# Start of a fused layer kernel: small loads issued from ScalarE's queue, own tokens first on SyncE's, and another count of dummy matrix products

## The edit

ScalarE issues the transfers of `vt`, `ident` and the two copies of the halo, ahead of its first computation; it also takes over the wait for the halo's rows to be zero. SyncE's first transfer is then the own tokens, followed by the window matrix and the stream. The dummy products are 17 before the transposes of the own tokens and 18 behind them, where they were 28 and 11.

```diff
-WARM_UP = 28
-WARM_TOKENS = 11
+WARM_UP = 17
+WARM_TOKENS = 18
@@ sync engine
-            sp.dma_start(vt[:], k.vt).then_inc(vt_in, 16)
-            sp.dma_start(ident[:], k.ident).then_inc(const_in, 16)
             for p in PIECES:
                 if p == ("scale", 0):
                     sp.dma_start(xa[:, 0:D], k.xk[0][:, 0:D]).then_inc(x_in[0], 16)
-                    sp.wait_ge(xh_zero, 1)
-                    for r in (0, LO_ROWS):
-                        sp.dma_start(xh[r:r + 2 * HALO, :], k.xh).then_inc(halo_in, 16)
                     sp.dma_start(win8[:], k.win).then_inc(win_in, 16)
@@ scalar engine
+            act.dma_start(vt[:], k.vt).then_inc(vt_in, 16)
+            act.dma_start(ident[:], k.ident).then_inc(const_in, 16)
+            act.wait_ge(xh_zero, 1)
+            for r in (0, LO_ROWS):
+                act.dma_start(xh[r:r + 2 * HALO, :], k.xh).then_inc(halo_in, 16)
             act.wait_ge(vt_in, 16)
             nc.scalar.activation(th_c[:].rearrange("p a j -> p j a"),
```

## What the kernel has to compute

```python
shift, scale, gate = ada_params(c, ada_w[l], ada_b[l])          # silu(c) @ W_ada + b_ada
hx = rms_norm(x, norm_g[l]) * (1.0 + scale[:, None]) + shift[:, None]
hc = rms_norm(ctx, norm_g[l]) * (1.0 + scale_c) + shift_c
ux, gpx, qax, kvax, gmx, mpx, mmx = split_in(hx @ w_in[l])
...                                                             # latent attention, 16 heads, keys of x and ctx
attn_x = block_attention(qn_x, qr_x, kn, kr, v)
pool_x = pool_mix(ux, w_pool[l], pool_scale[l])                 # window sums (2, 4, 8, 16) over tokens
x = x + gate[:, None] * merge_branches(pool_x, gpx, attn_x, gmx, mpx, mmx, ...)
return rms_norm(x, final_g)
```

## Where the time went without the edit

| | |
|---|---|
| time, median of 3 runs | 329.78 us (329.05 to 329.84) |
| profiled execution, its own time | 329.03 us |
| span of the slowest core in it | 327.2 us (all cores 322.1 to 327.2) |
| busy: PE, DVE, ACT, POOL | 95%, 64%, 56%, 43% |
| chain that ended last, by engine | PE 76%; DVE 11%; DMA 5%; ACT 4%; issue 3% |
| from issue to landing: `ident` (64 KB), `vt` (21.5 KB), `xh` (64 KB) | 3.6, 1.6, 6.4 us |

### Profiler output for the unedited kernel

One profiled execution on the slowest core, in us unless ns is written; L12 is line 12 of the kernel. 1 busy time (PEld: TensorE's weight loads), 2 busy tenths in 40 slices (PEclk: granted clock), 3 DMA queues, 4 the chain that ended last, 5 costly groups with the idle time before them and its releaser, 6 DMA issues.

```text
span 327.2 us, 4958 instructions; the slowest of 8 cores (322.1 to 327.2 us)
## 1 busy us (share of the span) xinstructions
PE 311.4 (95%) x1940; PEld 268.3 (82%) x1940; DVE 208.1 (64%) x301; ACT 183.2 (56%) x253; POOL 142.0 (43%) x116
## 2 busy tenths in 40 slices
PE   8998999999989998999999999999999899789992
PEld 8867899889678786897898898888988789677782
DVE  1655766756772369557457556547179597678985
ACT  3735766605378283756646566575362853946543
POOL 2100996008306256614614624542560795087700
PEclk9999999999999999999999999999999999799998
DMA  5999999946993999684675756738726959483921
GB/s 130 316 342 324 345 322 347 336 153 186 273 293 100 279 305 279 190 217 141 190 217 153 209 184 197 210 107 229 213 104 197 291 179 322 137 260 126 300 87 64
DMA packets 11896, 72.51 MB, mean 222 GB/s; under 512 B 1600, under 2 KB 1856, under 8 KB 3808
## 3 DMA queue, kind: packets, MB, share of 16 engines
q1 hardware_dynamic: 11728, 71.92, 71.4%
q10 hardware_dynamic: 144, 0.26, 0.2%
HBM read 71.65 MB, written 0.52 MB: 221 GB/s over the span
## 4 chain that ended last, share of the span: by engine, by line
PE 76%; DVE 11%; DMA 5%; ACT 4%; issue 3%; SPq 0%; ACTq 0%; DVEq 0%
PE psW L261 7%; PE psW L262 7%; PE psW L263 7%; PE psT L1400 7%; PE psW L1476 4%; PE psW L1560 4%; DVE wlo L595 3%; PE psO L263 3%; PE psO L262 3%; PE psO L261 3%; DMA wraw<-in_stream 2%; PE psS L1667 2%; PE psS L1665 2%; PE psS L1663 2%; PE psS L1664 2%
## 5 line engine op out<-in xcount | busy, mean ns | idle before, releaser
L595 POOL TENSOR_TENSOR wlo<-wraw,whi 128x512 fp32r<-128x512 f32 x76 | 106.2, 1432 | 119.6 <-ACT whi L718 119.6
L718 ACT ACTIVATE whi<-wraw 128x2048 fp32r<-128x2048 f32 x36 | 68.7, 1914 | 14.0 <-DMA wraw<-in_stream 11.8
L595 DVE TENSOR_TENSOR wlo<-wraw,whi 128x2048 fp32r<-128x2048 f32 x17 | 41.9, 2470 | 21.7 <-ACT whi L718 21.7
L990 DVE TENSOR_TENSOR ptL<-psT,ptH 128x512 fp32r<-128x512 f32 (+1 forms) x48 | 27.2, 593 | 20.0 <-ACT ptH L718 20.0
L261 PE MATMUL psW<-whi,hTH 128*128 128x512 f32 x80 | 32.9, 412 | 3.2 <-DVE wlo L595 1.2
L718 ACT ACTIVATE ptH<-psT 128x512 fp32r<-128x512 f32 (+1 forms) x48 | 23.5, 525 | 21.0 <-PE psT L1400 21.0
L1214 DVE TENSOR_REDUCE nmax<-psS 128x1 f32<-128x1280 f32 x16 | 23.8, 1489 | 16.9 <-PE psS L1667 16.9
L263 PE MATMUL psW<-whi,hTL 128*128 128x512 f32 x80 | 31.3, 391 | 0.0
L262 PE MATMUL psW<-wlo,hTH 128*128 128x512 f32 x80 | 31.2, 391 | 0.0
L881 ACT ACTIVATE E<-psS,nmax 128x1280 f32<-128x1280 f32 x16 | 21.3, 1331 | 12.3 <-DVE nmax L1214 12.3
L1400 PE MATMUL psT<-ident,E 128*128 128x128 f32 x160 | 22.9, 274 | 2.3 <-DVE ptL L990 2.3
(11 more groups left out here) (227 smaller groups left out, 728.2 us busy)
## 6 DMA issues: line engine op xcount, KB each, us to landing
wraw<-in_stream SPq DMA_DIRECT2D x58, 1024.0 KB, 7.2
xs<-in_xk SPq DMA_DIRECT2D x4, 1024.0 KB, 26.7
row<-in_rows SPq DMA_DIRECT2D x6, 256.0 KB, 8.1
xa<-in_xk SPq DMA_DIRECT2D x2, 512.0 KB, 11.6
wv<-in_wv SPq DMA_DIRECT2D x1, 1024.0 KB, 11.3
wkv<-in_wkv SPq DMA_DIRECT2D x1, 768.0 KB, 14.5
gate<-in_gate_b SPq DMA_DIRECT2D x1, 512.0 KB, 11.2
xo<-in_xk SPq DMA_DIRECT2D x1, 512.0 KB, 7.8
```

The costliest lines, as they stand in the source:

```text
L595: last = engine.tensor_tensor(lo(p)[:, cols], raw(p)[:, cols], hi(p)[:, cols].bitcast(F32), ALU.subtract)
L718: return nc.scalar.activation(out, x, ACT.Copy, scale=scale)
L990: return tt(out, x, h.bitcast(F32), ALU.subtract)
```

## Forecast, written ahead of the run

A chain to the first window product (own tokens land, ScalarE and VectorE process them, then the halo) bounds the first 15 us; 15.12 - 0.9 gives 14.2 or less, 0.9 to 1.1 us won: 328.7 us, range 327.6 to 329.9.

## On the chip

Slower: a run takes 0.92% more time than it did.

The changed kernel takes 332.71 us (median of 11 runs) against 329.3 us for the kernel before: the ratio is 1.0092, 95% interval 1.0073 to 1.0111. It is slower by 0.9%, about 3 us, where 1 us of gain was forecast. The ratio leaves out one execution of each kernel, of 348 us, that fell in a slower state of the chip; the medians include it.

A forecast was written before the change was run, and what follows sets the result against it.

The forecast's parts named there:

- The stream moves up by nearly 2 us: SyncE's queue, start of kernel: the stream is issued nearly 2 us sooner, while the DMA engines are half empty (share 0.47).
- whether the weight slice would bind: First weight slice, reached by TensorE at 12.9 us: it need not bind, window products following at about 14.0.
- The halo lands sooner too: First 15 us: the halo lands sooner, but adds nothing, as ScalarE is taken up by the own tokens until then.
- Tokens 0.9 us sooner: Start of SyncE's queue: own tokens issued at about 0.74 us instead of 1.62, 0.9 us sooner, perhaps 1.5.
- 17 dummies end at about 7.7 us, just where the tokens land: TensorE ahead of the transposes: 34 instructions (two per dummy) end at about 7.7 us, just where the own tokens land.
- The rival that the prediction named: 17 dummies end before tokens land, TensorE idles; 44 instructions at double price cost up to 4 us, 332 us; slower 0.12.
- A lead won there should last: Behind the first 15 us TensorE is busy nearly throughout, so the 0.9 to 1.1 us won should last.

## Review

### Why the prediction was wrong

**Main cause.** The changed kernel took 332.71 us against 329.3 because the halo, which the first window product needs, landed late, and it landed late because SyncE now issued its bulk transfers ahead of it. With four small transfers taken off its queue, SyncE issues the window matrix and the first 1 MB pieces of the weight stream 1.86 us sooner, the pieces at 1.62 us instead of 3.48, and so ahead of the halo, which ScalarE issues at 1.86. The halo took 8.7 us to land on the mean of eight cores instead of 6.0, and the first window product slipped from 14.95 to 17.14 us (15.12 to 17.80 on the slowest core). Shown by one edit: all small loads left on ScalarE's queue in the changed order, old dummy counts, but the window matrix held back to 2.86 us and the stream to 3.23, the kernel took 328.45 us against 328.89 before (ratio 0.9980, 0.9959 to 1.0001), with the halo landing in 4.6 us. Without the hold it took 332.5 us against 329.67 (ratio 1.0108). Whether the window matrix or the pieces do the more was not separated, nor how they delay the halo inside the DMA engines.

**"The stream moves up by nearly 2 us": true, and the step that failed.** The prediction took it as harmless, because the DMA engines were half empty at 3 to 4 us (share 0.47). That share was no measure of room. In the same stretch after the change it was 0.82, though no packet of 8 KB or more, the size of the stream's, had moved by then on the slowest core of either kernel. What was asked of it was only whether the weight slice would bind, and on the slowest core the changed kernel did not wait for that slice. That the earlier issue could hold up the small loads was put at nothing. "The halo lands sooner too" was the opposite of what came: it landed 10.6 us into the kernel on the mean (1.86 + 8.7) instead of 8.1 (2.1 + 6.0). The Trainium skill, "DMA: Bandwidth & Descriptors", section "Issuing engines are not separate DMA queues", says that transfers of different issuing engines interleave on the same DMA engines and that a second issuer saves only issue time. The trace agrees: on ScalarE's queue the vectors landed in 1.7 us while SyncE moved nothing, and in 6.1 beside its transfers, and the issue time saved (1.86 us of SyncE's) is what brought the harm.

**A tempting wrong cause.** The halo stands on ScalarE's queue behind 256 small packets of vectors and unit matrix, and with it taken out of that place (halo on SyncE's queue) the kernel took 328.86 us, as before (329.0). But that edit also moved the stream's start to 3.17 us. Put first on ScalarE's queue with the stream at 1.61 us, the halo still took 8.3 us, and the vectors, now issued at 2.74 us behind it and behind the stream's start, took 12.3: the kernel took 337.74 us against 328.89.

**"Tokens 0.9 us sooner": the issue came true, the use did not.** The own tokens went out at 0.73 instead of 1.62 us, and on the slowest core landed 6.2 us later, at about 6.9, where they had landed at 8.6. ScalarE began with them only at 9.70, held by the vectors: it waits for them (8.06), computes a tanh (0.22), loads a table (1.28) and takes a root, all ahead of the tokens' squares. The prediction counted the landing of the tokens and passed over what stands ahead of it in ScalarE's order. With window matrix and stream held back the vectors still landed 5.6 us behind their issue (before 1.7). On the mean the own tokens were in at 6.1 us, and their squares started at 8.03 instead of 8.25, on every core 1.6 us behind the start of the tanh. So the hoped-for gain was in the landing and was lost in this wait; an order with the tokens' squares ahead of the tanh was not tried.

**"17 dummies end at about 7.7 us, just where the tokens land": off, without effect on the time.** They ended between 6.3 and 7.8 us, 6.55 on the slowest core, and TensorE then stood 3.10 us for the unit matrix, on which the prediction had put no wait at all. On three of eight cores the granted clock of the stretch from 10 to 15 us was 0.50 or 0.66, and on two of them TensorE came later to the window product than the halo did. Still, the counts alone, with the transfers as before, gave 329.31 us against 329.67, ratio 0.9992. The rival that the prediction named, an idle TensorE and the slow rate for up to 4 us, gave the right direction and time (332 us) for a reason that the runs refute: back at 28 and 11 dummies, the queue change took 332.5 us. The agreement is luck, and its sum was off as well: 44 instructions at 0.112 us more each are 4.9 us, not 4, and 4 lost against 1 won from 329.8 is 332.8.

**"A lead won there should last": right, with the sign turned.** Over the eight cores the mean delay was 2.2 us at the first window product, 2.6 at the transposes of the third token tile (31.74 to 34.31 us), 2.6 at the first attention transposes (113.79 to 116.36), 2.3 near 190 us and 1.8 at the end (324.55 to 326.38). The step from 2.2 to 2.6 goes with the clock: on the slowest core TensorE was idle ahead of the window products, the granted clock was 0.50 for over 3 us behind that, and the stretch to the second weight slice took 4.97 us instead of 3.40; two more cores had 4.8 and 5.0 there, the other five 3.4 as before. Why 0.8 us are given back late was not looked into.

### What to carry to other kernels

Taking small loads off a queue does not only free them: it lets everything behind them start sooner, and a bulk stream that starts sooner can delay the very loads that were moved. Ask what else is in flight between a critical load's issue and its landing, and issue it ahead of the stream, whichever engine does it. When a change is undone in parts, check in the trace what else each part moves: here the edit that put the halo back on SyncE's queue, meant to test its place among small packets, also issued the stream later, and that is what repaired the time.

### What the runs showed of the hardware that was not expected

- Vectors of 21.5 KB took 1.6 to 1.8 us from issue to landing with nothing ahead of them, on either queue; 3.9 to 6.3 us beside one transfer of 512 KB on the other queue; 3.7 to 8.5 with 1 MB pieces issued about 1 us behind them besides, and 10.3 to 13.3 with such pieces issued 1 us ahead of them, and the halo ahead of them on their own queue. The spread between the cores of one execution is large.
- At the start, products run at half the later rate while the granted clock reads 1.00 in each stretch of 1 us: 6 against 12 products in one us in the kernel before, at 3 to 4 and at 9 to 10 us. Behind a later idle time the row does show it: 0.50, with 3 to 6 window products in one us.
- More dummies ahead of the transposes did not guard the clock: with 28 as with 17, TensorE idle for 2 to 3 us ahead of the window products was followed by a granted clock of 0.50 on the slowest core.
